# A hybrid DeltaNet and RG-LRU layer: weight products moved between the stages of a head

**Profile.** How to read it: one execution, slowest core, us unless ns; L and a number is a source line. 1 busy time by engine, 2 the same in 40 slices (tenths; PEclk the granted TensorE clock), 3 DMA queues, 4 the chain that set the end, 5 groups by cost and what they waited for, 6 DMA issues and landing times.

```text
span 1469.4 us, 24459 instructions
## 1 busy us (share of the span) xinstructions
PE 1382.1 (94%) x8198; PEld 1243.2 (85%) x8198; DVE 1011.5 (69%) x2101; ACT 750.8 (51%) x1878; POOL 122.3 (8%) x144
## 2 busy tenths in 40 slices
PE   6899989999999899989999998999999988699997
PEld 3699979987998799879978997999799964588886
DVE  4875877786778778877876797779677955622222
ACT  3734473646465655656474637464736564511110
POOL 3001000100010001000000000010001000411211
PEclk9999999996999999999998999999899999799999
DMA  8221021121012111111111111111201270542440
GB/s 318 81 85 43 16 58 34 46 63 41 19 46 65 43 30 61 35 44 46 46 34 53 36 46 34 58 46 34 69 20 46 67 315 17 159 127 72 123 128 29
DMA packets 95203, 100.48 MB, mean 68 GB/s; under 512 B 4293, under 2 KB 81350, under 8 KB 94058
## 3 DMA queue, kind: packets, MB, share of 16 engines
q1 hardware_dynamic: 92138, 88.38, 19.5%
q0 software_dynamic: 2944, 10.49, 1.8%
HBM read 83.55 MB, written 15.30 MB: 67 GB/s over the span
## 4 chain that ended last, share of the span: by engine, by line
PE 82%; ACT 7%; issue 5%; DVE 4%; DMA 1%; SPq 0%; DVEq 0%; POOL 0%; ACTq 0%; POOLq 0%
PE bank L720 14%; PE bank L722 14%; PE bank L721 14%; PE bank L1025 13%; PE bank L888 3%; PE bank L932 3%; PE bank L977 2%; PE bank L848 2%; PE bank L995 2%; PE bank L987 2%; PE bank L968 2%; PE bank L963 2%; PE bank L810 2%; ACT L1178 1%; PE bank L945 1%
## 5 line engine op out<-in xcount | busy, mean ns | idle before, releaser
L720 PE MATMUL bank<-hT_hi,w_hi 128*128 128x384 f32 (+1 forms) x1224 | 439.2, 359 | 3.2 <-DVE hT_lo L1477 3.1
L722 PE MATMUL bank<-hT_hi,w_lo 128*128 128x384 f32 (+1 forms) x1224 | 416.9, 341 | 0.0
L721 PE MATMUL bank<-hT_lo,w_hi 128*128 128x384 f32 (+1 forms) x1224 | 416.3, 340 | 0.0
L720 PEld LDWEIGHTS bank<-hT_hi,w_hi 128*128 128x128 f32 x1224 | 233.3, 191 | 6.9 <-issue 3.2
L721 PEld LDWEIGHTS bank<-hT_lo,w_hi 128*128 128x128 f32 x1224 | 233.5, 191 | 1.2
L722 PEld LDWEIGHTS bank<-hT_hi,w_lo 128*128 128x128 f32 x1224 | 232.3, 190 | 0.0
L1314 ACT ACTIVATE arena<-bank,arena 128x128 f32<-128x128 f32 x272 | 78.6, 369 | 184.0 <-PE bank L977 183.9
L1533 DVE SCALAR_TENSOR_TENSOR arena<-arena 128x1154 f32<-128x1154 f32 x96 | 135.9, 1416 | 3.5 <-DVE arena L1531 1.1
L1025 PE MATMUL bank<-wo_hi,ot_hi 128*128 128x512 f32 x288 | 113.3, 393 | 13.5 <-DVE ot_lo L1851 13.1
L1025 PE MATMUL bank<-wo_lo,ot_hi 128*128 128x512 f32 x288 | 113.0, 392 | 0.0
L1025 PE MATMUL bank<-wo_hi,ot_lo 128*128 128x512 f32 x288 | 113.0, 392 | 0.0
(11 more groups left out here) (233 smaller groups left out, 2375.4 us busy)
## 6 DMA issues: line engine op xcount, KB each, us to landing
w_raw<-w_in SPq DMA_DIRECT2D x51, 512.0 KB, 4.0
arena<-scr_G SPq DMA_DIRECT2D x16, 576.0 KB, 4.8
ot<-scr_o SPq DMA_DIRECT2D x9, 1024.0 KB, 6.5
arena<-x_sample SPq DMA_DIRECT2D x16, 512.0 KB, 7.6
arena<-ada_w SPq DMA_DIRECT2D x8, 1024.0 KB, 16.3
wo<-w_out SPq DMA_DIRECT2D x4, 2048.0 KB, 22.4
scr_o<-arena POOLq DMA_DIRECT2D x8, 576.0 KB, 3.1
scr_o<-arena POOLq DMA_DIRECT2D x8, 512.0 KB, 2.9
```

What stands on the lines that cost most here:

```text
L720: pe.matmul(out, w_hi[:, slot, k], hT_hi[:, k, cols], start=first, stop=False)
L721: pe.matmul(out, w_hi[:, slot, k], hT_lo[:, k, cols], start=False, stop=False)
L722: return pe.matmul(out, w_lo[:, slot, k], hT_hi[:, k, cols], start=False, stop=last)
```

**Starting point.**

| | us |
|---|---|
| time, median of 3 (range) | 1481.55 (1479.29 to 1482.73) |
| the profiled execution's own time, and its span | 1471.06, 1469.4 |
| busy in the span: PE, DVE, ACT | 1382.1 (94%), 1011.5 (69%), 750.8 (51%) |
| one head in the middle, from one scan's start to the next | 139.6 |
| its scan: length, PE, DVE, ACT busy | 46.0: 45.65, 32.72, 20.05 |
| its `phase_a` | 62.8: 61.09, 55.48, 37.10 |
| the next joins | 30.8: 25.98, 21.43, 24.68 |

**Task.**

```python
h = rmsnorm(x, pre_w) * (1 + scale) + shift      # 1152 tokens (128 context, 1024 latent) x 1024
proj = h @ w_in                                  # q, k, v, z, beta, a, rx, gate
qkv = silu(short_conv(proj[..., :OFF_Z], conv_w))         # width 4; then q, k, v by head (8 heads of 128)
# DeltaNet, both directions, in chunks (the kernel's are of 128 tokens: 9 a head)
kk = einsum('ncd,nsd->ncs', k * beta, k) * decay
tmat = strict_lower(kk) + eye                    # solved for u and w: the kernel inverts it
attn = lower(einsum('ncd,nsd->ncs', q, k) * decay)
v_new = u_i - w_i @ s;  o = qd_i @ s + attn_i @ v_new;  s = s * gl_i + kd_i.T @ v_new    # scan over chunks
o_dn = rmsnorm(o_f + flip(o_b), norm_w) * silu(z)
# RG-LRU, both directions
xf = short_conv(rx) + conv_b;  r, i = sigmoid(xf @ w_r + b_r), sigmoid(xf @ w_i + b_i)
a = exp(-8 * r * softplus(-lam));  h = a * h_prev + sqrt(1 - a * a) * i * xf
o_rg = (h_f + h_b) * silu(gate)
y = concat([o_dn, o_rg]) @ w_out;  out = x + gate * rmsnorm(y, post_w)
```

**Change tried.** The scan keeps 36 units instead of 48 (most in its first four steps), the other twelve follow the turns of k in the next stage; the last eight units of the gate tile move from that stage into the second level of the joins, with a PSUM bank of their own. The four taps of the convolution of v, its SiLU and the split of q's weights move behind the scores. The split of v's weights moves from the scan's first steps to step 2.

```diff
-SCAN_FILLS = [6, 6, 6, 5, 5, 5, 5, 5, 5]
-assert sum(SCAN_FILLS) == 2 * 3 * KT
+SCAN_FILLS = [6, 6, 6, 6, 3, 3, 2, 2, 2]
+IN_SCAN = sum(SCAN_FILLS)
...
         def proj_bank(n):
-            return banks[(n + (n >= 16)) % 2]
+            return banks[7 if n == 17 else (n + (n >= 16)) % 2]
...
# TensorE, project
-                        elif n >= 16:
-                            pe.wait_ge(gate_tanh.sem, gate_tanh.next(b, n - 14))
+                        elif n == 16:
+                            pe.wait_ge(gate_tanh.sem, gate_tanh.next(b, 2))
+                        elif n == 17:
+                            pe.wait_ge(dZ_taken.sem, dZ_taken.next(b, 24))
...
# TensorE, phase_a
                 turn(kT, (2, 3, 4))
+                if not first:
+                    project(IN_SCAN, 48 - IN_SCAN, b)
                 project(48, 3, b)
...
-                project(128, 16, b)
+                project(128, 8, b)
...
# TensorE, joins
                         if g > 0:
                             join(g - 1)
+                            if level and g < 5:
+                                project(134 + 2 * g, 2, b - 1)
...
# TensorE, joins_gate
-                if i in (3, 4):
-                    pe.wait_ge(proj_taken.sem, proj_taken.prev(b, 14 + i))
+                if i == 3:
+                    pe.wait_ge(proj_taken.sem, proj_taken.prev(b, 17))
...
# ScalarE, phase_a
-                high_w(1, (w_loaded[1].at(b, 2) if not first else 4) * 16)
-                act.wait_ge(conv_done.sem, conv_done.at(b, 4))
-                act.activation(v_conv, v_conv, ACT.Silu, scale=2.0).then_inc(silued.sem, 1)
-                take_projection(6, b)
+                if not first:
+                    take_projection(4, b)
...
-                    if d == 0:
-                        take_projection(7, b)
+                    if d == 0 and not first:
+                        take_projection(5, b)
+                take_projection(6, b)
...
                     act.activation(hcc["rstd"], hcc["rstd"], ACT.Sqrt).then_inc(o_rooted.sem, 1)
+                high_w(1, (w_loaded[1].at(b, 2) if not first else 4) * 16)
+                take_projection(7, b)
+                act.wait_ge(conv_done.sem, conv_done.at(b, 4))
+                act.activation(v_conv, v_conv, ACT.Silu, scale=2.0).then_inc(silued.sem, 1)
                 take_projection(8, b)
...
-                    if d:
-                        take_projection(17, b)
...
# ScalarE, joins (at its end)
                 take_joined(1, 5)
+                take_projection(17, b - 1)
...
# ScalarE, scan
-                    if step == 0 and not last:
+                    if step == 2 and not last:
                         high_w(1, w_loaded[1].at(b, 1) * 16)
...
-                        if not last and done[0] < 5:
+                        if not last and done[0] < 4:
...
-                    take_projection(5, b)
...
# VectorE, phase_a
-                dve.wait_ge(proj_taken.sem, proj_taken.at(b, 6))
-                for t in range(4):
-                    conv(3, v_conv, b + 1, t)
                 if not first:
                     mean_o(b)
...
-                low_w(1, w_lo_made.at(b, 4))
                 own.settle()
...
                 dve.wait_ge(scores_taken.sem, scores_taken.next(b, 28))
+                low_w(1, w_lo_made.at(b, 4))
+                dve.wait_ge(proj_taken.sem, proj_taken.at(b, 6))
+                for t in range(4):
+                    conv(3, v_conv, b + 1, t)
                 if not first:
                     norm_o(b)
                 low_w(0, w_lo_made.at(b, 5))
...
# VectorE, scan
-                        if step == 1:
+                        if step == 2:
                             low_w(1, w_lo_made.at(b, 2))
```

**Outcome.** The kernel now needs 8.0% more time.

The changed kernel takes 1594.15 us (median of 10; 1588.3 to 1598.23) against 1476.96 us of the kernel before on the same chips: 1.080 times, 95% interval 1.0766 to 1.0834, 117 us more. Its profiled execution has a span of 1590.3 us against 1469.4.

A forecast was written before the change was run, and what follows sets the result against it. TensorE was taken to bound the loop over heads, though not alone, with VectorE pacing the scan's late steps. Per head -0.4 + 3.3 + 1.3 = +4.2 us, times seven heads +29 us: 1511 us, range 1490 to 1527.

The forecast's parts named there:

- The scan was said to gain only 0.4 us: Scan: loses twelve units, 6.4 us of TensorE work, but VectorE paces its late steps, so only some 0.4 us gained.
- The terms as written: Scan steps: -1.0 us each for steps 4 and 5, -0.8 for step 8, +0.5 for step 3, +2.0 for step 2.
- 1.0 us less for step 4: Scan, step 4: counted as -1.0 us, one of the terms behind the scan's gain of some 0.4 us.
- `phase_a` was said to end with the joins 3.3 us later: Stage behind the scan: z's late load delays the inverse about 4.8 us; the joins start about 3.3 us later.
- The joins' second part was to grow by 1.3 us: Joins: eight units (4.2 us) go into waits of 3.7 us and push gate products ScalarE's chain needs; about +1.3 us.
- The step that failed: Ahead of the joins: TensorE has 2 us more work, not enough until the late inverse; joins start about 3.3 us later.
- The rival named in the forecast: Scan shrinks by nearly all of 6.4 us, joins fill their waits: some 4 us a head gained, 1455 us; faster 0.16.

**Why the prediction was wrong.**

The forecast was slower, by 29 us, 1511 us in a range up to 1527. The direction was right; the measured 1594 us lies far outside.

**What was right.** The scan was said to gain only 0.4 us of the 6.4 us of products taken from it, as VectorE paces its late steps: in the head shown it went from 46.0 to 45.5 us, and the step that lasted 4.87 us lasts 4.77. The number is in part luck. The terms as written add up to 0.3; one of them, 1.0 us less for step 4, came out as 0.7 us more; and the first step is 1.6 us shorter, which no term had: in the kernel before, that head's scan begins with some 3 us at the lower clock (0.96 over the scan). Over seven heads the scan takes 0.2 us less. `phase_a` was said to end with the joins 3.3 us later: it grew by 4.1 us. The joins' second part was to grow by 1.3 us: it grew by 1.5.

**The step that failed** is the one by which the joins start about 3.3 us later, since TensorE has 2 us more work until then and idles for the rest. It booked TensorE's idle at its own length and put the price of a slower clock behind it at nothing. The main cause of the result is what that idle did: ahead of the joins TensorE waits 3.6 to 3.7 us in every head, and its granted clock then falls to 1.2 GHz, half of the other level. In seven of eight heads it stays there for most of the joins' first part, at a mean of 0.59 of full clock, where the same part in the kernel before has 1.00 in the head shown. The same 132 products take 27.95 us and not 19.0. Over eight heads these parts take 218.5 us against 154.3, which is 64 us of the 117. Filling the idle with twenty products a head that nobody reads brought them back to 155.5 us and the kernel from 1594 to 1537 us, though it does more work. Putting the eight units back in front of the joins, where they fill the idle, gave 1521 us.

The Trainium skill says on the page "TensorE: Matmul & The Clock Gate", section "HAM oscillation — how this bites in real kernels", that a wait inside a loop can leave TensorE throttled at the start of every turn, so that the cost is paid each time. The trace agrees: the fall comes back in each of the eight heads, in the first for a shorter time (22.7 us). The same page of the Trainium skill, section "What's actually happening", says of the slow products with which a kernel starts that, for modeling, "the ramp penalty is <1% of a typical kernel span". That figure doesn't cover a fall that comes back: here the joins' first parts grew by 64 us of 1590, 4%.

**What opens the idle was named wrongly too.** The forecast put it on the twelve units moved out of the scan, which make the weights of the z tile late, and so the inverse of the 32-blocks on VectorE. The load did come late: VectorE waited 3.1 us for it. But with the twelve units back in the scan the idle was 3.61 us, the same, and the time 1582 us. With the eight units of the gate tile moved alone, in the kernel before, the idle was 2.8 us and the clock fell: 1525 us. ScalarE's chain behind the gate products (tanh, decay, square, a take, then the copies that the joins need) takes 10.4 us from the first gate product; 16 units behind those products had covered it, eight don't. The forecast had the eight units only as a burden in the joins. Letting the inverse start 4.3 us earlier, past z's load, changed nothing (1595 us): it waited 3.25 us for the next tile, and ScalarE's chain ended no sooner. Whether the late load alone would open an idle as long, were ScalarE's chain shorter, stays open.

**Terms that were missing.** The last head's load of the output gate's weights (`ada_w`) is issued only behind the last projection group; that group now lies in the joins, and the last scan waits 12.0 us once. And the convolution of v behind the scores was taken as free. Moved alone (with v's weights split at the scan's step 2) it made the kernel 48 us slower (1528 us), with TensorE waiting 2.0 us a head for q's weights, which VectorE now splits behind the scores, and 0.9 us for a bank. With the twelve units in front of the scores those waits are hidden, but then the stage is 5.2 us longer for units that the scan doesn't give back in time: 1521 us, much the same. The parts don't add: eight units 45 us and reorder 48 us, each alone, with the twelve units neutral beside the reorder, against 117 us together. The two waits are some 3 us of the 5.8 that the reorder costs in a head. The rest goes with the scan, 1.7 us longer on average, and with the clock: in six of seven heads it stood at the lower level right behind the wait of 2.0 us, and TensorE is busy in that stage for 63.2 us with the products that take 61.1 us in the kernel before. How much each of these is worth wasn't tested.

**The rival named in the forecast**, a scan shorter by nearly all of its 6.4 us, did not come: it got 0.5 us in the head shown and 0.2 on average.

**What to carry to other kernels.**

Filling work that stands ahead of a wait may be what keeps TensorE's clock up, so before moving it, take from the timeline what the wait's releaser still has to do and see whether the rest of the filling covers it. Price an idle of some microseconds (here 2.8 to 3.7) ahead of a stage of small products by that stage at half clock, not by the idle's length, and look at the granted clock of each stage and not at TensorE's busy share. When a wait is moved out of a chain, look at what the next tile's wait will be, since a late supply is met again further on.

**What was not expected of the hardware.**

After an idle of 3.6 us the small products of the joins did not bring the clock back for over 20 us, though TensorE counted as busy throughout (27.95 of 27.95 us, granted clock 0.59). After an idle of 2.8 us the outcome varied between heads of one execution: 26.7 us at 0.62 in some, 21.6 us at 0.84 in others, with six products still at 0.88 us right behind the idle. With the eight units back ahead of the joins, the idle at the same place was 0.5 to 0.8 us in six of the eight heads, and the first part took 19.0 us in each of those six, at 1.00 in the one whose window is shown.

Shorter waits were followed by falls too, in some heads and not in others. With the reorder alone, a wait of 2.0 us ahead of products of 386 columns was followed within 1.2 us by a stretch at 0.50 in six of seven heads, and the clock was back at 1.00 within 4 us. In the kernel before, in the joins of its second head, a wait of 1.09 us at 341.05 was followed by some 24 us at the lower level, of which this row shows the joins' second part (11.7 us in the heads at full clock):

```profile
346.52:361.87 15.35, 14.85 (x67) 11.19 (x67) 8.72 (x12) 9.13 (x14) 0.00 (x0) 0.50 0.12 35
```

The same wait of 1.09 us stands in the other heads, where the clock fell for a shorter time or not at all; what decides between them wasn't tested.
